# Hybrid attention and mixture-of-experts block: bias rows without flip products, the next expert's rows turned in halves behind the bias, and another order of the last output group

**Trace summary.** One profiled execution on the slowest core, in us unless ns is written; L12 is line 12 of the kernel. 1 busy time (PEld: TensorE's weight loads), 2 busy tenths in 40 slices (PEclk: granted clock), 3 DMA queues, 4 the chain that ended last, 5 costly groups with the idle time before them and its releaser, 6 DMA issues. The chain is left out here.

```text
span 1780.4 us, 23527 instructions
## 1 busy us (share of the span) xinstructions
PE 1679.6 (94%) x8030; PEld 1326.1 (74%) x8030; DVE 1369.5 (77%) x1441; ACT 1139.5 (64%) x1155; POOL 212.3 (12%) x236
## 2 busy tenths in 40 slices
PE   5999887879998899999999999999999999999995
PEld 4658654448887778888888888888888888888884
DVE  3259676562335769999999999999999999999983
ACT  3443456562223377777777777777777777777773
POOL 0000000000000211111111211121112111211110
PEclk9999889699999799999999999999999999999998
DMA  7411300004225599999999999999999999999990
GB/s 221 133 37 38 118 1 25 1 1 142 95 95 192 194 315 362 377 364 371 373 375 364 366 376 371 371 375 374 367 370 371 378 368 365 377 375 366 365 370 20
DMA packets 107203, 468.11 MB, mean 263 GB/s; under 512 B 17595, under 2 KB 19835, under 8 KB 74380
## 3 DMA queue, kind: packets, MB, share of 16 engines
q1 hardware_dynamic: 93696, 442.54, 65.7%
q0 software_dynamic: 11344, 24.32, 5.3%
q10 hardware_dynamic: 2108, 0.53, 0.1%
HBM read 459.82 MB, written 23.11 MB: 271 GB/s over the span
## 5 line engine op out<-in xcount | busy, mean ns | idle before, releaser
L1930 DVE TENSOR_TENSOR lo<-raw,hi 128x2048 fp32r<-128x2048 f32 x384 | 869.9, 2296 | 91.4 <-ACT hi L1704 89.1
L1704 ACT ACTIVATE hi<-raw 128x2048 fp32r<-128x2048 f32 x384 | 733.1, 1918 | 159.5 <-PE bank L1469 159.5
L1467 PE MATMUL bank<-hi,xT_hi 128*128 128x512 f32 x1024 | 406.6, 397 | 6.0 <-issue 3.4
L1469 PE MATMUL bank<-hi,xT_lo 128*128 128x512 f32 x1024 | 401.1, 392 | 0.0
L1468 PE MATMUL bank<-lo,xT_hi 128*128 128x512 f32 x1024 | 400.4, 391 | 0.0
L1467 PEld LDWEIGHTS bank<-hi,xT_hi 128*128 128x128 f32 x1024 | 193.4, 189 | 44.9 <-issue 3.8
L1469 PEld LDWEIGHTS bank<-hi,xT_lo 128*128 128x128 f32 x1024 | 193.2, 189 | 41.0
L1468 PEld LDWEIGHTS bank<-lo,xT_hi 128*128 128x128 f32 x1024 | 193.7, 189 | 38.4
L1467 PE MATMUL bank<-hi,aT_hi 128*128 128x512 f32 x512 | 203.9, 398 | 2.6 <-DVE aT_lo L1935 2.6
L1469 PE MATMUL bank<-hi,aT_lo 128*128 128x512 f32 x512 | 200.1, 391 | 0.0
L1468 PE MATMUL bank<-lo,aT_hi 128*128 128x512 f32 x512 | 199.9, 390 | 0.0
(11 more groups left out here) (281 smaller groups left out, 2003.1 us busy)
## 6 DMA issues: line engine op xcount, KB each, us to landing
raw<-w_gate_up SPq DMA_DIRECT2D x256, 1024.0 KB, 7.9
raw<-w_down SPq DMA_DIRECT2D x128, 1024.0 KB, 7.5
w_raw<-w_in SPq DMA_DIRECT2D x16, 1024.0 KB, 5.1
hankel<-vec_dram POOLq DMA_DIRECT2D x4, 1024.0 KB, 6.2
w_raw<-w_out SPq DMA_DIRECT2D x4, 1024.0 KB, 5.0
x_in<-x SPq DMA_DIRECT2D x4, 512.0 KB, 6.8
x<-x SPq DMA_DIRECT2D x1, 2048.0 KB, 7.8
w_raw<-w_branch_a SPq DMA_DIRECT2D x2, 1024.0 KB, 5.9
```

Of the source, the lines that this page charges most:

```text
L1467: te.matmul(out, a[0], b[0], start=first, stop=False)
L1469: return te.matmul(out, a[1], b[0], start=False, stop=last)
L1704: ac.activation(hi[k][:], raw[slot(s, p, m, RAW)][:], ACT.Copy).then_inc(unit_hi, 1)
L1930: ve.tensor_tensor(lo[k][:], raw[slot(s, p, m, RAW)][:], hi[k][:].bitcast(F32), ALU.subtract).then_inc(unit_lo, 1)
```

**Starting point.**

| what | value |
| --- | --- |
| median of 3 runs | 1786.28 us (1785.56 to 1786.69) |
| the profiled execution: its time | 1782.51 us |
| the profiled execution: its span | 1780.4 us |
| PE busy | 1679.6 us, 94% |
| DVE busy | 1369.5 us, 77% |
| ACT busy | 1139.5 us, 64% |
| mean granted TensorE clock | 0.965 of full speed |

**Reference program.**

```python
SEQ, D_MODEL, HEAD_DIM = 512, 1024, 64
def hybrid_layer(x, ...):
    h = rms_norm(x, attn_norm)
    (a_q, c_k, c_v, s_k, s_v, w_k, w_v, a_g, b_q, b_ckv, i_q, i_k, i_w, g_a, g_b) = split(h @ w_in)
    # 8 heads over compressed blocks, selected blocks and a window; 8 heads over the
    # top-128 keys by the index score; logits are q.k * scale + tab[rel_bucket(t - s)]
    o_a = nsa_attention(q_a, kc, vc, ks, s_v, kw, w_v, branch_gates, rel_bias[:, :8])
    o_b = dsa_attention(q_b, k_b, v_b, i_q, i_k, i_w * 8 ** -0.5, rel_bias[:, 8:])
    merged = sigmoid(g_a) * (o_a @ w_branch_a) + sigmoid(g_b) * (o_b @ w_branch_b)
    x = x + merged @ w_out
    # top 4 of 32 experts for each token, each with
    #   y = clamped_swiglu(xb @ w_gate_up[e] + b_gate_up[e]) @ w_down[e] + b_down[e]
    return x + moe_ffn(rms_norm(x, ffn_norm), w_router, b_router,
                       w_gate_up, b_gate_up, w_down, b_down)
```

**Modification.** The overlapping read now lands in the bias tile itself, and the bias stays with its queries in reverse order. The queries and the index queries are written in reverse order within each tile of 128, by ScalarE copies that read their bank backwards; the index weights and the gates, which have queries on partitions, are turned over by one product each; the causal cuts are mirrored; and the attention output is read backwards when it leaves its bank. The last output group is cut into half tiles (one unit of weights each) in the order (tile, unit) = (0,0) (1,0) (0,1) (1,1) (2,0), turn 0, (2,1), turn 1, logits 0, (3,0), (3,1). In an expert step the rows of the next expert are turned after the bias products, in 16 half transposes (64 tokens by 128 columns) in place of 8 whole ones: the tokens 0 to 63 into bank 6 and 64 to 127 into bank 7. ScalarE's and VectorE's work on them moves from unit 8 to after unit 11. Left out below: the same exchange in the rarely run branch for experts with over 128 tokens, semaphore declarations and call sites that only gain an argument.

```diff
@@ -98,7 +98,8 @@
     w_hi = [sb(f"w_hi{i}", [P, 4, 512], 76 + 8 * i, F32R) for i in range(2)]
     w_lo = [sb(f"w_lo{i}", [P, 4, 512], 92 + 8 * i, F32R) for i in range(2)]
     bias = sb("bias", [P, 2 * NH, S], 108)
-    hankel = [sb(f"hankel{i}", [P, 4, S], 140 + 8 * i) for i in range(2)]
+    iw_rows = sb("iw_rows", [P, NT, NH], 17.53125)
+    gate_rows = sb("branch_gate_rows", [P, NT, NH * 3], 18.25)
     attn_gain = sb("attn_gain", [P, D], 156)
     square = sb("square", [P, D], 160)
     ckv_gain = sb("ckv_gain", [P, P], 164)
...
@@ -211,9 +212,13 @@
         return max(dst + src.shape[-1] for dst, src in units[u])
 
 
-    AUX = ["vec0", "vec1", "ik", "ckvT", "kv"] + [f"bias{h}" for h in range(2 * NH)] \
-        + ["ck", "cv"] + [f"bqT{c}" for c in range(4)] + [f"aqT{c}" for c in range(4)] \
-        + ["hid", "kT0", "kT1", "kcvc", "kT2", "kT3", "kT4", "kcT"]
+    AUX = ["vec0", "vec1", "ik", "iw", "ckvT", "kv", "ck", "cv"] + [f"bqT{c}" for c in range(4)] + [f"aqT{c}" for c in range(4)] \
+        + ["hid", "gates", "kT0", "kT1", "kcvc", "kT2", "kT3", "kT4", "kcT"]
+
+    def backward(columns):
+
+        blocks = columns.rearrange("p (n q) -> p n q", n=NT)
+        return blocks, blocks[:, :, ::-1]
 
     def aux(name):
         return bank[:, 6 + AUX.index(name) % 2, :]
...
         pl.wait_ge(vec_stored, 16)
         for q in range(4):
             if q >= 2:
-                pl.wait_ge(aux_made, AUX.index(f"bias{4 * q - 5}") + 1)
+                pl.wait_ge(w_hi_made, q + 4)
             src = bass.AP(io["vec_dram"].tensor, 4 * q * 5 * P, [[1, P], [5 * P, 4], [1, S]])
-            pl.dma_start(hankel[q % 2][:], src).then_inc(hankel_loaded[q % 2], 16)
+            pl.dma_start(bias[:, 4 * q:4 * q + 4, :], src).then_inc(bias_loaded, 16)
             if q == 1:
                 pl.wait_ge(aux_out, AUX.index("ik") + 1)
                 pl.dma_start(ikT[HD:P, :], ikT[0:HD, :]).then_inc(ik_copied, 16)
         for qi in range(1, NT):
             pl.wait_ge(idx_added, qi * NH)
             part = score[qi][:, qi * P:(qi + 1) * P]
-            pl.affine_select(out=part, in_=part, compare_op=ALU.is_ge, fill=MASKED, base=0,
-                             pattern=[[-1, P]], channel_multiplier=1).then_inc(causal_cut, 1)
+            pl.affine_select(out=part, in_=part, compare_op=ALU.is_ge, fill=MASKED, base=P - 1,
+                             pattern=[[-1, P]], channel_multiplier=-1).then_inc(causal_cut, 1)
         pl.wait_ge(aux_out, AUX.index("cv") + 1)
...
@@ -425,11 +430,10 @@
             project(g, 2 * g)
             project(g, 2 * g + 1)
 
-        def flip_bias(heads):
-            for h in heads:
-                dst = aux_begin(f"bias{h}")
-                te.wait_ge(hankel_loaded[(h // 4) % 2], 16 * (h // 8 + 1))
-                te.matmul(dst, flip[:], hankel[(h // 4) % 2][:, h % 4, :], start=True, stop=True).then_inc(aux_made, 1)
+        def turn_over(name, rows):
+
+            m = te.matmul(aux_begin(name)[:, 0:rows.shape[-1]], flip[:], rows, start=True, stop=True)
+            m.then_inc(aux_made, 1)
 
         def transpose_q(name, rows):
             for c in range(4):
@@ -440,6 +444,8 @@
 
         project_group(G_CKV)
         project_group(G_IQ)
+        te.wait_ge(proj_out, 4)
+        turn_over("iw", iw_rows[:].rearrange("p t h -> p (t h)"))
         te.wait_ge(normed, NT + 1)
         dst = aux_begin("ckvT")
...
         m.then_inc(aux_made, 1)
-        flip_bias(range(0, 8))
         project_group(G_BQ)
-        flip_bias(range(8, 16))
         project_group(G_AQ)
 
         project_group(G_CS)
...
             m.then_inc(aux_made, 1)
 
+        te.wait_ge(proj_out, 4 * NG)
+        turn_over("gates", gate_rows[:].rearrange("p t g -> p (t g)"))
         te.wait_ge(normed, NT + 4)
         transpose_k(0)
         transpose_k(1)
...
@@ -648,25 +654,26 @@
             m.then_inc(mT_made, 1)
         merge_group(8)
 
-        def last_group(t):
-            _, _, c, us = MERGE[9]
+        def last_group(t, i):
+            u = MERGE[9][3][i]
             if t == 0:
-                te.wait_ge(branch_out, 16)
-                te.wait_ge(w_lo_made, us[1] + 1)
-            for i, u in enumerate(us):
-                for kk in range(4):
-                    a = (mT_hi[:, 4 * i + kk, t * P:(t + 1) * P], mT_lo[:, 4 * i + kk, t * P:(t + 1) * P])
-                    m = mm3(bank[:, 4 + t, :], a, wt(u, kk, 0, 512), i == 0 and kk == 0, i == 1 and kk == 3)
-                if i == 1 or t == 0:
-                    m.then_inc(proj_step, 1)
-
-        last_group(0)
-        last_group(1)
+                te.wait_ge(w_lo_made, u + 1)
+                if i == 0:
+                    te.wait_ge(branch_out, 16)
+            for kk in range(4):
+                a = (mT_hi[:, 4 * i + kk, t * P:(t + 1) * P], mT_lo[:, 4 * i + kk, t * P:(t + 1) * P])
+                m = mm3(bank[:, 4 + t, :], a, wt(u, kk, 0, 512), i == 0 and kk == 0, i == 1 and kk == 3)
+            if i == 1 or t == 0:
+                m.then_inc(proj_step, 1)
+
+        for t, i in ((0, 0), (1, 0), (0, 1), (1, 1), (2, 0)):
+            last_group(t, i)
         mem["turn_tile"](te, 0)
-        last_group(2)
+        last_group(2, 1)
         mem["turn_tile"](te, 1)
         mem["logits_tile"](te, 0)
-        last_group(3)
+        last_group(3, 0)
+        last_group(3, 1)
 
 
...
+                    ac.activation(iw_rows[:, t, :], b[:, P:P + NH], ACT.Copy, scale=NH ** -0.5).then_inc(proj_out, 1)
                 elif g == G_IQ:
-                    ac.activation(iqT[:, t, :], b, ACT.Copy).then_inc(proj_out, 1)
+                    ac.activation(backward(iqT[:, t, :])[0], backward(b)[1], ACT.Copy).then_inc(proj_out, 1)
                 elif g in (G_BQ, G_AQ):
                     rows = bq_rows if g == G_BQ else aq_rows
                     ac.activation(rows[:, t * NH:(t + 1) * NH, :], b.rearrange("p (h d) -> p h d", h=NH), ACT.Copy).then_inc(proj_out, 1)
...
                 aux_copy("ckvT", ckvT[:], aux("ckvT"))
                 v = aux("kv").rearrange("p (t n) -> p t n", t=NT)
                 aux_copy("kv", k_rows[:, :, 4, :], v[:, :, 0:HD], inc=False)
                 aux_copy("kv", v_dsa[:], v[:, :, HD:2 * HD])
-                for h in range(8):
-                    aux_copy(f"bias{h}", bias[:, h, :], aux(f"bias{h}"))
             elif g == G_BQ:
                 ac.wait_ge(proj_out, 12)
                 square_rows(bq_rows[:])
...
                 aux_copy("cv", craw[1][:], aux("cv"))
                 for c in range(4):
-                    aux_copy(f"bqT{c}", bqT[:, c, :], aux(f"bqT{c}"))
+                    aux_copy(f"bqT{c}", backward(bqT[:, c, :])[0], backward(aux(f"bqT{c}"))[1])
                 for c in range(4):
-                    aux_copy(f"aqT{c}", aqT[:, c, :], aux(f"aqT{c}"))
...
@@ -811,6 +815,7 @@
                 ac.wait_ge(mean_made, 4)
             aux_copy(f"kT{j}", kT[:, j, :], aux(f"kT{j}"))
 
+        aux_copy("gates", gates[:], aux("gates")[:, 0:NT * NH * 3].rearrange("p (t g) -> p t g", t=NT))
         copy_kT(0)
...
@@ -887,7 +892,7 @@
         gr = groups[g]
         c0 = (0 if gr["mixer"] == "nsa" else 4) + 2 * gr["g4"]
         return (dst[:, c0:c0 + 2, gr["qi"] * P:(gr["qi"] + 1) * P],
-                bank[:, 6 + g % 2, 0:2 * P].rearrange("p (h q) -> p h q", h=2))
+                bank[:, 6 + g % 2, 0:2 * P].rearrange("p (h q) -> p h q", h=2)[:, :, ::-1])
 
 
     def vector(ve):
...
@@ -1244,8 +1250,8 @@
 
     GU, DN = DC, DC // 2
     AHEAD = 2
-    ACT_TURN, X_TURN = 2, 5
-    ACT_ROWS_AT, X_ROWS_AT = ACT_TURN + 3, X_TURN + 3
+    ACT_TURN = 2
+    ACT_ROWS_AT = ACT_TURN + 3
 
     def first_unit(s):
         return 12 * s - 4 if not isinstance(s, int) or s > 0 else 0
...
+
+    def turned(dst, b, tokens_apart):
+
+        if tokens_apart:
+            return dst[:, :, b * HD:(b + 1) * HD], bank[:, 6 + b, :].rearrange("p (c q) -> p c q", c=DC)
+        return dst[:, 4 * b:4 * b + 4, :], bank[:, 6 + b, :].rearrange("p (c q) -> p c q", c=4)
 
     def load_unit(sp, s, p, m, e_gu, e_dn, m_dn=None):
...
+        def transpose_half(dst, src, c, half):
+
+            r = slice(half * HD, half * HD + HD)
+            return te.matmul(dst, src[r, c * P:(c + 1) * P], ident[r, r], is_transpose=True, start=True, stop=True)
+
+        def x_out(src, event):
+
+            for c in range(8):
+                for b in range(2):
+                    m = transpose_half(bank[:, 6 + b, c * HD:(c + 1) * HD], src, c, b)
+                    if c == 7:
+                        m.then_inc(event, 1)
+
         def x_transpose(e_round, p, event, first=False):
             te.wait_ge(gathered[p], e_round)
-            rows_out(event, xg[p], first)
+            if not first:
+                te.wait_ge(rowsT_lo, event)
+            te.nop(nofuse=True)
+            x_out(xg[p], rowsT_made)
 
         def gate_up_step(s, p, x_event_end, act_turn=None, x_turn=None, base=None):
             te.wait_ge(rowsT_lo, x_event_end)
...
```

(82 more changed lines are left out.)

**Predicted.** TensorE was taken to bound the expert steps and nearly fill the projections, with VectorE close behind there. From 1786.3 us, less 12, 4 and 9, it forecast 1761 us, from 1746 to 1778 eight times in ten.

**Effect.** Run time went down by 1.6%.

| | median | runs | ratio to before, 95% interval |
| --- | --- | --- | --- |
| before | 1786.49 us | 4, 1785.56 to 1790.32 | |
| after | 1757.81 us | 4, 1755.05 to 1762.18 | 0.9838, 0.9811 to 0.9865 |

The change makes the kernel 28.7 us faster.

A forecast was written before the change was run, and what follows sets the result against it.

The forecast's parts named there:

- The flip products: Projections: removing sixteen bias flips frees 18.1 us of TensorE time (15.0 products, 3.1 idle), of which 12 us net is saved.
- The share of a third: Projections: VectorE, with the same top-8 rounds and less time for them, gives back about a third of the flips' time.
- the reversed copies: Projections and attention: copies in reverse order, together with the two small turn-overs, cost under 1 us.
- The last output group: Output product: starts on its first weight unit without waiting for the second; 4.5 us of idle hidden, 4 us net.
- The turn of the next rows: Some 30 expert steps: the turn costs 0.79 us each; half transposes behind the bias save an estimated 0.3 us, 9 us total.
- an overlap of half transposes: Expert steps: sixteen half transposes on the array's two halves should overlap in pairs; part of the 0.3 us a step.
- a saved change of form: Expert steps: half transposes behind the bias, which uses halves too, save a change of form; part of the 0.3 us.
- VectorE in the expert step: Subtractions before the sigmoid make VectorE about 1.3 us later at the next step's first weights; 2.1 us of slack is enough.
- The prediction's worst case: Half transposes cost what whole ones do, adding 24 us; flips keep only 6 us; ends at 1800 us; slower given 0.06.
- All three terms: Savings of 12 us from the flips, 4 us from the last output group and 9 us from the expert steps' turn.

**Why the prediction was right, and which terms were off.**

The main cause of the 28.7 us (1786.49 to 1757.81 us, ratio 0.9838, 0.9811 to 0.9865) is that TensorE, which sets the end in the projections, in the output product and in the expert steps, has less to do and waits less in each. Taken alone, the flip products' removal measured 13.2 us, the new turn of the next rows 13.3 us and the new order of the last output group 6.3 us. The three ratios (0.9933, 0.9932, 0.9965) add up to 1.70%, and the whole change measures 1.62%: that one part changes what another is worth does not show beyond the intervals.

The flip products. The prediction took them as TensorE work of 18.1 us on the path, of which VectorE with its top-8 rounds would give back a third, leaving 12. Alone their removal gave 13.2 us, and the first score product of attention moved from 211.0 to 197.4 us, 13.6 us, so a quarter was given back ahead of it. That VectorE's rounds took the rest is shown. Without the flips TensorE waits 2.8 us for the low part of a weight unit, which VectorE makes behind ten rounds, and the products behind that wait run at the lower of the two clock levels for a while (seven pitches in 3.06 us in place of 1.59): 4.3 us in all. With six rounds moved into gaps of the index scores that wait was gone and the first score came another 4.0 us earlier. Whether this lasts is open: in that run's profile attention ended no earlier, and the kernel took 16.4 us less than the one before on its chip, with an interval that overlaps that of the 13.2 us. The give-back was a little smaller than assumed, and one row shows a reason: in before VectorE sat idle for 4.0 us for the root of the queries' norm, which ScalarE computed behind eight bias copies, and without the copies this is 0.29 us. The share of a third itself was a guess. It leaned on VectorE being busy for 42.3 of 50 us from 190 us on, but most of that stretch is attention, which starts at 211.0 us; between 125 and 211 us, from the flips to attention, VectorE was busy for 68.7 of 86 us. That the reversed copies are cheap held too: an eviction that reads its bank backwards took 424 ns on VectorE and 378 ns on ScalarE, as forwards.

The last output group. The prediction counted 4.5 us of idle and put 4 us in its sum; alone it measured 6.3 us. The term left something out: the wait also costs the products behind it. In before the products after the idle start 0.43 us apart, the pitch at 1.2 GHz, until that at 2.4 GHz (0.227 us) returns; from 563.95 to 567.05 us seven pitches take 3.10 us in place of 1.59, so the pause cost 1.5 us more. From the first transpose of the merged rows to the last turn of the router the stage went from 61.0 to 54.8 us. The page "TensorE: Matmul & The Clock Gate" of the Trainium skill, in its part 1, has two clock levels, 1.2 and 2.4 GHz, and 426.7 ns from start to start at 512 columns in the lower one; the 0.43 us agree.

The turn of the next rows. The prediction took 0.3 us a step, 9 us, from an overlap of half transposes and a saved change of form (from products on all 128 rows of the array to products on 64 of them, and back); it measured 0.39 us in the trace between the products around bias and turn, 0.40 us in the length of a step, and 13.3 us alone (the expert products' stretch fell from 1116.0 to 1103.0 us). The reasons held as far as they were tested and the size was an underestimate; each brings little without the other. The eight whole transposes put behind the bias brought 4.0 us (ratio 0.9977, 0.9963 to 0.9991), the half ones left ahead of unit 5 nothing clear of the noise (ratio 0.9999, 0.9981 to 1.0016); in the length of a step that is 0.11 and 0.05 us. Halves are quicker, 0.64 us against 0.79 in the old place, but between products on the whole array they start 0.1 us late, and most of the gain is gone. Behind the bias products, which use 64 rows too, they take 0.59 us (0.20 us less) without that delay, and the bias products take 0.57 us in place of 0.66 (0.09 us less). A third part was not in the prediction: each such block, of whole transposes too, has 0.1 us more than a pitch between the first and the second product behind it, and with bias and turn side by side this is paid once (0.10 us less). The page "TensorEngine Tiling (Array Packing)" of the Trainium skill says under Key Properties that a change of tiling mode drains TensorE. The trace agrees for a change from whole rows to 64 of them, with about 0.1 us on the way in and as much on the way out; between products on 64 columns and on the whole array (31.28 and 31.51 us in before) it shows no delay. The prediction's worst case, half transposes that cost what whole ones do, is ruled out: sixteen took 0.59 us, 37 ns each, against 99 ns for a whole one. That they overlap in pairs was not tested by itself. A half one has half of the columns, so by that alone sixteen would take 0.79 us, as an estimate; the 0.59 us speak for some overlap, but no run has halves that all lie on the same rows.

VectorE in the expert step. The prediction held that the two subtractions ahead of the activation leave enough room: 2.1 us of slack less 1.3, so 0.8. In the trace 1.4 us were left between the first low part and the product that needs it, and TensorE's only waits from 640 us on are the two that before has too. Counted from the start of the bias products, VectorE's first split came 1.2 us later, as said (8.53 us in place of 7.33); but the turn now stands behind the bias products as well, and the product that needs the split came 0.5 us later (12.18 us in place of 11.68), which the prediction left out.

The time. 1761 us was predicted, from 1746 to 1778, and 1757.8 measured. All three terms were too small: of the sum of 25 us the flips were short by about 1 us, the output group by 2 and the turn by 4. The whole change came out at 28.7 us, less than the 32.8 us of the three single runs, a difference well within the intervals; so the time lies nearer to the forecast than the terms do, and that part is luck.

**What to carry to other kernels.**

A small product on part of the rows, in the middle of a stream on the whole array, is here paid twice, for itself and for the change of form (0.1 us each way): put products that use part of the rows next to each other, and measure place and form together, as neither may show a gain alone. An operand that is in the wrong order can be left so if its partner can be written in the same order by a copy that is made anyway. Before counting all of a removed stretch of TensorE work, look at what the next engine does in that time: here the rounds on VectorE took back a quarter of it ahead of attention.

**What the runs showed of the hardware.**

An access that runs backwards along a bank cost nothing measurable: 128x256 evictions 424 ns (VectorE) and 378 ns (ScalarE) in either direction, a 128x512 copy of the index queries 598 ns on ScalarE against 599 ns.

A pause of 4.5 us ahead of the last output group was followed by products at the pitch of 1.2 GHz (0.43 us for 512 columns) for some 2.7 us, before that of 2.4 GHz (0.227 us) came back. Behind the pause of 2.8 us that the kernel without flip products has in its projections the same showed: seven pitches took 3.06 us in place of 1.59.

In stretches where TensorE is often idle the granted clock differs from one execution to the next with the same instructions: at the head of attention it was 0.68 in before and in the run without the flip products, and 0.58 in after's profile. Over the whole of attention it was 0.77 there and 0.80 to 0.84 in the seven other profiles; attention took 195.6 us against 188.3 to 192.3 us. So single profiles of this stage differ by up to 7 us, more than the new order of the last output group is worth. What sets it in one execution and not in another was not found.
